# A hybrid RWKV/short-convolution/PEER layer: 1024 instead of 896 columns of expert_v dense, 64 instead of 48 dots among the picks, no row sums ahead of the second weights

## What was changed

`expert_v` is split at 1024 columns: 1024 dense, 1024 gathered (VD, GV). Its tiles and rows get slots of their own size: four tile slots (two in memory that the first half has left free), and six row slots, laid over the old `u` row slots, so that the fourth tile and the first rows wait for the last dots that use them. 192 of the 256 dots come ahead of the picks and 64 among them, one a quad. The distance between picks and weights (LAG) is 5 quads instead of 6, the second block's weights are turned ahead of the last quad of the first, and no row sum stands ahead of them.

```diff
-        total = [view(b * GU, GU) for b in range(TB)]
-        v_row = [view(TB * GU, GU)] + [u_row[(n + TB * KTOP - UROWS) % UROWS] for n in range(UROWS)]
+        total = [view(b * GV, GV) for b in range(TB)]
+        pick_at = TB * GV
+        v_tile_at = [ring_at, pick_at + 5 * P, dense_at - VD, dense_at - 2 * VD]
+        v_tile = [view(a, VD) for a in v_tile_at]
+        v_row = [view(row_at + (n + UROWS - 1) % UROWS * GV, GV) for n in range(UROWS)]
...
             for j in range(NKEYS, 2 * NKEYS):
-                sp.wait_ge(tile_ps, j - 3)
-                sp.dma_start(u_tile[j % len(u_tile)].rearrange("p a b -> p (a b)"), v_dense[j - NKEYS]).then_inc(tile_land[j % len(u_tile)], 16)
+                sp.wait_ge(tile_ps, max(j - 3, NKEYS))
+                if j == NKEYS + 3:
+                    sp.wait_ge(u_dot, last_use(UROWS - 1))
+                sp.dma_start(v_tile[j % len(u_tile)], v_dense[j - NKEYS]).then_inc(tile_land[j % len(u_tile)], 16)
...
                 if n == 0:
+                    for q in range(TB * KTOP - WEIGH_AT, P // 4):
+                        weigh(q)
                     pool.wait_ge(tile_ps, NKEYS)
-                elif n < len(v_row):
-                    pool.wait_ge(u_dot, TB * KTOP - UROWS + n)
+                if n < UROWS:
+                    pool.wait_ge(u_dot, min(last_use(UROWS - 1) + n, TB * KTOP))
                 else:
                     pool.wait_ge(v_sum, n - len(v_row) + 1)
                 gather(v_row[n % len(v_row)], v_rows, b, k, v_land[n % len(v_row)])
-                if n == 0:
-                    for q in range(TB * KTOP - WEIGH_AT, P // 4):
-                        weigh(q)
-                if n == len(v_row) + ROWS_BEFORE - 1:
+                if n == len(v_row) - 1:
                     for q in range(P // 4, T // 4):
                         weigh(q)
...
             for q in range(T // 4):
-                if q == P // 4 + 3:
+                if q == P // 4 + 2:
                     gelu(0)
...
             for q in range(P // 4 - LAG - 1, P // 4):
-                if q == P // 4 - LAG + 2:
+                if q == P // 4 - LAG:
                     gelu(1)
                 keep_weights(q)
...
             turn_products(1)
             for q in range(P // 4 - LAG, P // 4):
+                if q == P // 4 - 1:
+                    turn_weights(1)
                 token_weights(q)
-            turn_weights(1)
...
-                w = u_tile[s].rearrange("p a b -> p (a b)")
+                w = v_tile[s]
                 for b in range(TB):
-                    for lo, hi in ((0, GROUP), (GROUP, KU * P)):
+                    for lo, hi in ((0, GROUP), (GROUP, VD)):
...
-                if q % 8 in (1, 3, 4, 6, 7) if q < P // 4 else q % 8 != 7:
-                    dots(ndot[0], ndot[0] + 1)
-                    ndot[0] += 1
+                dots(ndot[0], ndot[0] + 1)
+                ndot[0] += 1
                 if q >= P // 4 + LAG - 1:
                     weigh(q - P // 4 - LAG + 1)
             assert ndot[0] == TB * KTOP
             activations(1)
             for q in range(P // 4 - LAG + 1, P // 4):
+                if q == P // 4 - 1:
+                    weights(1)
                 weigh(q)
-            add_row()
-            add_row()
-            weights(1)
-            while nsum[0] < ROWS_BEFORE:
-                add_row()
             keep_weights(1)
...
+VD = 8 * P
+GV = D - VD
 EARLY = 48
-LATE = TB * KTOP - 48
-
-LAG = 6
-WEIGH_AT = LATE + 26
-ROWS_BEFORE = 4
+LATE = TB * KTOP - 64
+
+LAG = 5
+WEIGH_AT = LATE + 40
 POOL_TOKENS = ((2, 3), (3,))
-OUT_COLS = (slice(0, KU * P), slice(KU * P, D))
+OUT_COLS = (slice(0, VD), slice(VD, D))
+
+
+def last_use(s):
+    return TB * KTOP - (TB * KTOP - 1 - s) % UROWS
...
-        "v_dense": ev[:, :KU * P].reshape(NKEYS, NKEYS, KU * P), "v_rows": ev[:, KU * P:],
+        "v_dense": ev[:, :VD].reshape(NKEYS, NKEYS, VD), "v_rows": ev[:, VD:],
```

More of the change, by code:

```diff
@@ L246, in build_layer @@
         q_slot = [ring[:, 7, :], view(yT_at, D), view(yT_at + D, D), gw1]
-        total = [view(b * GU, GU) for b in range(TB)]
-        v_row = [view(TB * GU, GU)] + [u_row[(n + TB * KTOP - UROWS) % UROWS] for n in range(UROWS)]
+        total = [view(b * GV, GV) for b in range(TB)]
+        pick_at = TB * GV
+        v_tile_at = [ring_at, pick_at + 5 * P, dense_at - VD, dense_at - 2 * VD]
+        assert v_tile_at[1] + VD <= KC * T and v_tile_at[3] >= row_at + (UROWS - 1) * GU
+        v_tile = [view(a, VD) for a in v_tile_at]
+        v_row = [view(row_at + (n + UROWS - 1) % UROWS * GV, GV) for n in range(UROWS)]
+        assert row_at + UROWS * GV <= v_tile_at[3]
         spare = ring_at + 2 * KU * P
-        assert spare + 2 * P <= ring_at + SL
+        assert ring_at + VD <= spare and spare + 2 * P <= ring_at + SL
         pick_w = [[eq[:, 8 * i:8 * (i + 1), :].rearrange("p a b -> p (a b)") for i in range(4)],
-                  [view((TB + 1) * GU + i * P, P) for i in range(4)],
-                  [idx1f[:, 0, :], view((TB + 1) * GU + 4 * P, P), view(spare, P), view(spare + P, P)]]
-        assert (TB + 1) * GU + 5 * P <= KC * T
+                  [view(pick_at + i * P, P) for i in range(4)],
+                  [idx1f[:, 0, :], view(pick_at + 4 * P, P), view(spare, P), view(spare + P, P)]]
         gw2, xf = view(half_at[0], D), view(half_at[0] + D, TB, D)
@@ L344, in sums @@
         def sums(b):
-            return ps[:, b * 5 * GROUP:b * 5 * GROUP + KU * P]
+            return ps[:, b * 5 * GROUP:b * 5 * GROUP + VD]
         def tile_of(a, n):
@@ L877, in _ @@
             act.wait_ge(v_sum, KTOP)
-            square(total[0], 12, GU)
+            square(total[0], 12, GV)
             act.wait_ge(fin_a, 1)
             act.wait_ge(tile_ps, 2 * NKEYS)
-            square(sums(0), 8, KU * P)
+            square(sums(0), 8, VD)
             act.wait_ge(fin_a, 2)
             act.wait_ge(gated, 2)
-            square(sums(1), 9, KU * P)
+            square(sums(1), 9, VD)
             norm(0, 2)
             act.wait_ge(v_sum, TB * KTOP)
-            square(total[1], 13, GU)
+            square(total[1], 13, GV)
             norm(1, 7)
@@ L1787, in gate_sums_of @@
                 dve.wait_ge(tile_ps, 2 * NKEYS)
-                tt(ff[b][:, 0:KU * P], sums(b), gw2[:, 0:KU * P], ALU.mult).then_inc(gated, 1)
+                tt(ff[b][:, 0:VD], sums(b), gw2[:, 0:VD], ALU.mult).then_inc(gated, 1)
             def gate_total(b):
                 dve.wait_ge(v_sum, (b + 1) * KTOP)
-                tt(ff[b][:, KU * P:], total[b], gw2[:, KU * P:], ALU.mult).then_inc(gated, 1)
+                tt(ff[b][:, VD:], total[b], gw2[:, VD:], ALU.mult).then_inc(gated, 1)
             def finish(b):
@@ L1809, in _ @@
                     activations(0)
+                if q == P // 4 + 2:
+                    weights(0)
                 if q == P // 4 + 3:
-                    weights(0)
-                if q == P // 4 + 4:
                     keep_weights(0)
-                if q % 8 in (1, 3, 4, 6, 7) if q < P // 4 else q % 8 != 7:
-                    dots(ndot[0], ndot[0] + 1)
-                    ndot[0] += 1
+                dots(ndot[0], ndot[0] + 1)
+                ndot[0] += 1
                 if q >= P // 4 + LAG - 1:
```

## What the kernel has to compute

```python
def peer_ffn(h, w_q, sub_keys_1, sub_keys_2, expert_u, expert_v):
    ...
    def block(args):                      # 128 tokens, 128 experts a token
        h_t, idx, g = args
        u = jnp.take(expert_u, idx, axis=0)
        act = jax.nn.gelu(jnp.einsum('td,tkd->tk', h_t, u), approximate=False)
        vv = jnp.take(expert_v, idx, axis=0)
        return jnp.einsum('tk,tkd->td', g * act, vv)
    ...
# then x + gate2 * rms_norm(ff, post_ffn_w)
```

## Where the time went without the edit

| | before |
|---|---|
| time, median of 3 (lowest to highest) | 2071.39 us (2071.12 to 2071.8) |
| the profiled execution's own time, its span | 2071.82 us, 2070.1 us |
| TensorE (PE) busy | 1829.0 us, 88% |
| VectorE (DVE) busy | 1387.3 us, 67% |
| GpSimd (POOL) busy | 788.6 us, 38% |
| ScalarE (ACT) busy | 417.7 us, 20% |
| DMA | 622.54 MB, mean 301 GB/s |

### Its profile

One profiled execution on the slowest core, in us unless ns is written; L12 is line 12 of the kernel. 1 busy time (PEld: TensorE's weight loads), 2 busy tenths in 40 slices (PEclk: granted clock), 3 DMA queues, 4 the chain that ended last, 5 costly groups with the idle time before them and its releaser, 6 DMA issues.

```text
span 2070.1 us, 24580 instructions
## 1 busy us (share of the span) xinstructions
PE 1829.0 (88%) x8897; PEld 1438.1 (69%) x8897; DVE 1387.3 (67%) x2603; ACT 417.7 (20%) x848; POOL 788.6 (38%) x803
## 2 busy tenths in 40 slices
PE   3899999999999999999999999598879998999500
PEld 3788888888887547888888888487765554555200
DVE  6845556565655302488888875799886656666798
ACT  2022222222222102111111111298730000000000
POOL 2022322332133000255344433437885435443675
PEclk8799999999999999999999999799989999999855
DMA  9937546654664645499999999966439999999998
GB/s 395 418 139 268 223 150 225 257 187 177 249 227 182 264 141 203 164 334 407 409 409 408 407 405 409 388 194 177 131 143 409 410 411 410 410 409 409 394 366 314
DMA packets 140451, 622.54 MB, mean 301 GB/s; under 512 B 15536, under 2 KB 15664, under 8 KB 117040
## 3 DMA queue, kind: packets, MB, share of 16 engines
q1 hardware_dynamic: 66192, 316.70, 39.6%
q0 software_dynamic: 73728, 302.02, 38.1%
q10 hardware_dynamic: 416, 2.25, 0.3%
HBM read 616.72 MB, written 4.19 MB: 300 GB/s over the span
## 4 chain that ended last, share of the span: by engine, by line
PE 39%; DMA 33%; DVE 19%; POOL 5%; issue 3%; ACT 1%; DVEq 0%; ACTq 0%; POOLq 0%
DMA arena<-in_v_rows,arena 16%; PE ps L964 15%; DMA arena<-in_u_rows,arena 14%; DVE arena L1713 6%; PE ps L1012 5%; DVE arena L1782 4%; POOL arena L563 4%; PE ps L1047 4%; DVE arena L1405 2%; DVE ps L1721 2%; PE ps L1333 2%; PE ps L1188 2%; PE ps L1052 2%; DMA arena<-in_ada 1%; PE ps L1304 1%
## 5 line engine op out<-in xcount | busy, mean ns | idle before, releaser
L1782 DVE SCALAR_TENSOR_TENSOR arena<-arena 128x1152 f32<-128x1152 f32 x254 | 360.4, 1419 | 166.3 <-DMA arena<-in_v_rows,arena 155.2
L1362 PE MATMUL ps<-arena 128*128 128x512 f32 (+1 forms) x1024 | 388.5, 542 | 7.0 <-DMA arena<-in_v_dense 6.4
L563 POOL DMA_INDIRECT arena<-in_u_rows,arena x256 | 258.4, 1009 | 355.1 <-DVE arena L1713 292.1
L1278 PE MATMUL ps<-arena 128*128 128x256 f32 x1792 | 386.9, 379 | 0.0
L563 POOL DMA_INDIRECT arena<-in_v_rows,arena x256 | 280.5, 1096 | 244.4 <-DVE arena L1782 210.7
L1278 PEld LDWEIGHTS ps<-arena 128*128 128x128 f32 x1792 | 340.4, 190 | 46.2
L964 PE MATMUL ps<-arena 128*128 128x256 f32 x1440 | 339.3, 379 | 0.0
L1362 PEld LDWEIGHTS ps<-arena 128*128 128x128 f32 x1024 | 201.5, 197 | 193.1 <-issue 121.3
L1713 DVE SCALAR_TENSOR_TENSOR arena<-arena,ps 128x1152 f32<-128x1152 f32 x208 | 279.3, 1351 | 68.4 <-DMA arena<-in_u_rows,arena 60.3
L964 PEld LDWEIGHTS ps<-arena 128*128 128x128 f32 x1440 | 262.0, 190 | 29.4
L1384 DVE SCALAR_TENSOR_TENSOR arena<-arena 128x2048 f32<-128x2048 f32 x60 | 142.8, 2380 | 0.0
(11 more groups left out here) (268 smaller groups left out, 2060.2 us busy)
## 6 DMA issues: line engine op xcount, KB each, us to landing
arena<-in_ada SPq DMA_DIRECT2D x96, 1024.0 KB, 5.1
arena<-in_u_dense SPq DMA_DIRECT2D x128, 448.0 KB
arena<-in_v_dense SPq DMA_DIRECT2D x128, 448.0 KB
arena<-in_w_in SPq DMA_DIRECT2D x45, 1024.0 KB, 6.8
arena<-in_w_tail SPq DMA_DIRECT2D x32, 1024.0 KB, 7.0
arena<-in_w_in SPq DMA_DIRECT2D x12, 512.0 KB, 16.7
arena<-in_u_rows,arena POOLq DMA_INDIRECT x256
arena<-in_v_rows,arena POOLq DMA_INDIRECT x256
```

What stands on the lines that cost most here:

```text
L563: nc.gpsimd.indirect_dma_start(out=row, out_offset=None, in_=table[:, :], in_offset=bass.IndirectOffsetOnAxis(ap=i32(idx[:, b, k:k + 1]), ...
L1278: last = mm(bank(5 + j % 2, 0, T), u_tile[j % len(u_tile)][:, k, :], h2T[:, k, :], start=(k == 0), stop=(k == KU - 1))
L1362: last = mm(sums(b)[:, lo:hi], dense[:, b, j // 2, :, j % 2], w[:, lo:hi], start=(j == 0), stop=(j == NKEYS - 1))
L1782: stt(total[b], row, w, total[b], ALU.mult, ALU.add).then_inc(v_sum, 1)
```

## Measured

Faster: a run takes 1.6% less time than it did.

| | before | after |
|---|---|---|
| time, median of 4 (lowest to highest) | 2071.6 us (2071.12 to 2072.34) | 2039.2 us (2038.48 to 2040.3) |
| ratio, 95% interval | | 0.9842 [0.983, 0.9854] |
| span of the profiled execution | 2070.1 us | 2038.6 us |
| TensorE (PE) busy | 1829.0 us | 1881.9 us |
| VectorE (DVE) busy | 1387.3 us | 1350.9 us |

What follows compares the result with a forecast made beforehand. It took VectorE alone before the picks, waiting second weights after them, and DMA in the last stage as the bounds: 2071.4 - 3 - 14 - 20 = 2034 us, range 2018 to 2053 us.

Steps and rivals of the forecast that it cites:

- three sources: Sixteen dots moved among the picks, -3 us; second weights waiting less, -14 us; last stage moving fewer bytes, -20 us.
- The last stage: Dense tiles and gathered rows of expert_v, bound by DMA at 410 GB/s: 8.4 MB less moved, together -20 us.
- The rows-only end: After the last dense tile only gathered rows move, at 371 GB/s; this part shrinks from about 105 to 30 us.
- the bytes saved: Four to five rows fewer fetched ahead, so about 5 MB saved inside the last stage, 13 us.
- the higher rate: Dense part some 50 us longer, so more rows move beside tiles at 410 instead of 371 GB/s: another 6 us.
- The picks: Sixteen dots moved behind the picks' start: about 22 us sooner, 22 us back among them, 3 in waits; net -3 us.
- The second weights: About 29 us after the picks, behind ten gathers and four row sums; about half goes with six gathers, no sum: -14 us.
- The way to a slower kernel: Six row slots keep gathers' pace in rows per us; last stage 15 us longer, near 2086 us; chance of slower 0.05.

## Afterwards

### Why the prediction was right, and where its terms were off

The prediction was 2034 us, with a range of 2018 to 2053; 2039.2 us were measured. Its direction and its three sources hold. Two of its terms were too large, by 5 and 4 us, and one was too small by 4 us; that these partly cancel is luck, and the total came within 5 us for it.

**The last stage, the main cause.** The prediction said that the stage is bound by DMA, that 128 more columns dense and 128 fewer in each gather move 8.4 MB less, that TensorE's longer tiles are free, and put -20 us on it, four to five rows fewer being fetched ahead. By the trace it was -16.1 us (525.5 to 509.4 us). The columns are the main cause of the measured gain: with 896 columns dense again, and all else as changed, the kernel took 2067.9 us, 27 us of the 32.4 given back, all behind the first dense product of expert_v. That TensorE is no cost there was shown by leaving 128 columns out of its products with the same transfers: 10 us slower. The dense part fell from 449.4 to 397.7 us at 405 GB/s, but the rows left over needed 110.5 us at 338 GB/s instead of 49.3 at 334. In the dense part tiles and rows together fill the DMA engines (share 1.02 to 1.03, 405 to 410 GB/s). The Trainium skill, "HBM Reference", section "Specifications (TRN2)", gives about 425 GB/s for a core that streams alone, bounded by its 16 DMA engines; the trace stays 4% under that figure.

**The rows-only end was mis-sized.** The prediction had it shrink from about 105 to 30 us; it went from 116.6 to 49.3 us, 67 us less instead of 75. The prediction put 13 us on the bytes saved and 6 us on the higher rate at which rows move beside the tiles, 19 us that it wrote as 20. The bytes were worth 13.5 us; it is the rate's 6 us that shrank, to 2.6. The prediction took the rate of the rows-only end as given (371 GB/s), where it fell with the change, from a mean of 362 to 334 GB/s; at 362 this end would have been 4 us shorter. About half of the fall is in the middle of the stretch (371 to 357 GB/s), the rest at its edges, which weigh more in 49 than in 117 us. In the middle GpSimd sets the rate: it issues its gathers back to back, 1.08 us each and 0.30 us between them, with VectorE adding 1024 columns beside it, and waits for nobody. With the same transfers and the adds cut to 512 columns a gather took 0.94 us, the end went at 401 instead of 357 GB/s there, and the kernel took 2034.8 us, 6 us less than the changed one. The Trainium skill, "SBUF — State Buffer", section "Who interferes with whom", says that a VectorE instruction with two inputs in SBUF contends with a GpSimd instruction that reads SBUF, through a port that they share. The add has two such inputs and the gather reads its row numbers from SBUF, so gathers that are longer beside the adds agree with it, though by 0.14 us and not by the length of an add (1.285 us). No run here took the second input away, so this cause is argued and not shown.

**The picks: -3 us predicted, -6.7 us measured.** The prediction said that sixteen dots, moved out of the stretch in which only VectorE works, save 22 us there and cost 19 among the picks. The first pick came 22.5 us sooner, as predicted. Among the picks the dots cost 15.8 us, not 19. In the first half, where VectorE is full, twelve dots cost 14.9 us; in the second half four cost 0.9 us, for there the chain that ended last is mostly TensorE's, at about 2.86 us a quad. With 208 dots ahead of the picks and 48 among them again, and all else as changed, the kernel took 2047.9 us, 8 us more.

**The second weights: -14 us predicted, -8.7 us measured.** This is the step that missed by most: of a stretch of 29 us behind ten gathers and four row sums, "I expect about half of it to go". The prediction put no price on the six gathers that stay. They stand in GpSimd's order ahead of its share of the second one-hots, from 1489.7 to 1497.0 us, and VectorE was idle for 7.85 us until TensorE had the first of these one-hots. With VectorE making the first six quads' one-hots alone, the pause went, the first dense product came 6.9 us sooner and the kernel took 2032.8 us, 6 us less. Even the 8.7 us are not all gain: with the four row sums and their four gathers put back ahead of the second weights, these turned behind the last quad again, and all else as changed, the first dense product came 6.9 us later, but four more rows had been issued, the last stage was 5.8 us shorter, and the kernel took 2041.9 us, which can't be told from the changed one.

**The way to a slower kernel** that the prediction named, with 2086 us, was a pace fixed in rows per us. It didn't come: in the dense part a gather was issued every 2.26 us with 1152 columns and every 2.03 us with 1024, 261 and 258 GB/s.

The single undoings of the columns, the dots and the row sums (27, 8 and 1 us) add up to 36 us, more than the 32.4, but by no more than their uncertainty of about 4 us each. The seventh row slot, the shorter distance between picks and weights (5 quads instead of 6) and the earlier turn of the second weights were not tried each by itself.

### What to carry to other kernels

Where two streams share a full set of DMA engines, count bytes and what rate each stretch gets; in this stage 53 us more work of TensorE under the stream cost nothing, since it lasted no longer than the stream, and it even helped by keeping the better-paced mixture going. A DMA share near 1 does not say that the engines are at their best: 0.98 stood beside 357 GB/s, and 1.01 beside 401 with the same transfers. Moving work of a busy engine pays where it lands beside another limit: sixteen dots cost 22 us where VectorE worked alone and 15.8 us among the picks, nearly all of it in the half where VectorE is full. When a wait is taken out of an engine's order, read what stands next in that order, and price what the wait had been fetching meanwhile.

### What the runs showed of the hardware that was not expected

- A gather of 128 rows on GpSimd lasts 0.94 us with little beside it, about 1.08 us beside VectorE adds of 1024 columns and about 1.22 us beside adds of 1152 columns, with 0.30 us between two; means in the rows-only end are 0.937 us (adds cut to 512 columns), 1.137 us (1024) and 1.262 us (1152). The size of the rows is not the reason: in the kernel before, gathers of 1152 columns issued while VectorE was idle (1498.75 and 1500.00 us) had the 0.94 us too.
- Gathered rows alone reached 350 to 371 GB/s away from the edges of their stretch, and 401 GB/s with the adds cut to 512, where tiles and rows together had 405 to 410.
- 53 us less matrix work, with the same transfers, made the kernel 10 us slower.
